# Gate projection in sixteen half visits, thirteen of them by seven products

### What does this kernel compute?

```python
h = rms_norm(x, g_in)
proj = h @ w_in
(a_q, a_k, a_v, a_gate, b_cq, b_ckv, b_kr, b_gate, m_q, m_gate) = jnp.split(proj, points, axis=-1)
...
out_a = swa_sink_attention(qa, ka, va, a_sinks) * jax.nn.silu(a_gate)
out_b = mla_attention(qb_nope, qb_rope, kb_nope, kb_rope, vb) * jax.nn.silu(b_gate)
out_m = memory_cross_attention(qm, km, vm) * jax.nn.silu(m_gate)
mixed = jnp.concatenate([out_a, out_b, out_m], axis=-1)
return x + mixed @ w_o
```

### Which lines change?

The plain gate group is dropped, and all 2048 gate columns go through sixteen half visits of four units. Half visits 0 to 7 cover the first half of the contraction for eight column blocks of 256 and store partial results to HBM; half visits 8 to 15 cover the other half, load the partial results and finish the gates. Half visits 0, 1 and 8 are plain (24 matmuls per unit), the thirteen others use seven products (21 per unit). DVE and ACT build the activation sums during half visits 0 to 2 and 7 to 9; a build now is one DVE sequence of five operations. The weight sums move from DVE to POOL. The work after the last 512-column group (evacuation, its square sum, its two scalings) moves into the rotary key part and the first gate unit. Memory inputs are loaded over several half visits. PSUM banks are given to each half visit in the order in which they come free.

```diff
-G_KV, G_CQ, G_AQ0, G_AQ1, G_MQ, G_GATE0 = 0, 1, 2, 3, 4, 5
-NGROUP = G_GATE0 + 1
+G_KV, G_CQ, G_AQ0, G_AQ1, G_MQ = 0, 1, 2, 3, 4
+NGROUP = G_MQ + 1
 CPG = KT // 2
 CH_KR = NGROUP * CPG
 CH_GATE = CH_KR + 2
-NGV = 6
-CH_MEM = CH_GATE + NGV * CPG
+NGV = 8
+GPV = CPG // 2
+NHV = 2 * NGV
+CH_MEM = CH_GATE + NHV * GPV
 CH_OUT = CH_MEM + 2 * CPG
-NCH = CH_OUT - NGV * CPG
-
-
-NG = 4
-GORDER = ((4, 5, 6, 0, 1, 2, 3, 7),) + (tuple(range(CPG)),) * (NGV - 1)
-BUILDS = (("sums", 0), ("sums", 1), ("sums", 2), ("turn", 0), ("turn", 1), ("turn", 2), ("sums", 3), ("turn", 3))
+NCH = CH_OUT - NHV * GPV
+
+
+NG = GPV
+GATE_PLAIN = (0, 1, NGV)
+G_BUILDS = (("sums", 0), ("sums", 1), ("turn", 0), ("turn", 1), ("sums", 2), ("turn", 2), ("sums", 3), ("turn", 3),
+            ("sums", 4), ("sums", 5), ("turn", 4), ("turn", 5), ("sums", 6), ("turn", 6), ("sums", 7), ("turn", 7))
...
+        kept_before, summed_before, drained_before = [0], [0], [0]
+        for visit in range(NHV):
+            kept, drains = (1, (7, 9)[visit // NGV]) if by_products(visit) else ((4, 0), (0, 4))[visit // NGV]
+            kept_before.append(kept_before[-1] + kept)
+            drained_before.append(drained_before[-1] + drains)
+            summed_before.append(summed_before[-1] + len(gate_outputs(visit)) - 1)
+        G_KEPT, O_SUMMED, O_DRAINED = kept_before[NHV], summed_before[NHV], drained_before[NHV]
...
+        gate_bank, bank_wait = {}, {}
+        free = [(b, (acc_free, TT * NGROUP)) for b in (4, 5, 6, 7, 2, 3)] + [(b, (kr_raw, 1)) for b in (0, 1)]
+        for visit in range(NHV):
+            for p in gate_outputs(visit):
+                gate_bank[visit, p], bank_wait[visit, p] = free.pop(0)
+            free += [(gate_bank[visit, p], gate_freed(visit, p)) for p in gate_outputs(visit)]
...
+                visit, i = gate_unit(n - 2)
+                if i < 2 and 1 <= visit <= NGV:
+                    for q in ((0, 1), (2, 3))[i] if visit <= 2 else ((3, 0), (1, 2))[i]:
+                        store_partial(visit - 1, q)
+                if i in (1, 2) and NGV <= visit < NHV:
+                    load_partial(visit, i - 1)
+                if i == 3 and NGV + 1 <= visit < NHV:
+                    store_gates(visit - 1, 0)
+                if i == 0 and NGV + 2 <= visit:
+                    store_gates(visit - 2, 1)
...
+            for n in range(CH_GATE, CH_MEM):
+                if not by_products(gate_unit(n)[0]):
+                    continue
+                parts = w_raw[:, n % RAW, 0:896].rearrange("p (i n) -> p i n", n=P)
+                t1, w22, w21, t2, t4 = (parts[:, i, :] for i in (0, 3, 4, 5, 6))
+                pool.wait_ge(w_loaded[n % RAW], 16 * (n // RAW + 1))
+                steps.did(g.tensor_tensor(parts[:, 0:3:2, :], parts[:, 2:4, :], parts[:, 1:3, :], ALU.subtract))
+                steps.settle()
+                steps.did(g.tensor_tensor(t2, w22, t1, ALU.subtract))
+                steps.settle()
+                g.tensor_tensor(t4, w21, t2, ALU.subtract).then_inc(z_made, 1)
...
+            evacuate(G_MQ, between=lambda: high(CH_KR + 1))
...
+            def build(u):
+
+                j, x = u % GPV, x_tmp[u]
+                if u == 1:
+                    dve.wait_ge(t_stored, 16 * NPOST)
+                    dve.wait_ge(kr_saved, 16)
+                if u == 2:
+                    dve.wait_ge(g_low, gate_built("turn", 0))
+                if u == 3:
+                    dve.wait_ge(g_low, gate_built("turn", 2))
+                if u >= GPV:
+                    dve.wait_ge(w_used, CH_GATE + (NGV - 1) * GPV + j + 1)
+                do(v.tensor_tensor(x[:], h_hi[:, 2 * u:2 * u + 2, :].bitcast(F32), h_lo[:, 2 * u:2 * u + 2, :].bitcast(F32),
+                                   ALU.add))
+                x11, x21, x12, x22 = (x[:, k, half * HALF:(half + 1) * HALF] for k in range(2) for half in range(2))
+                s1, s2, s4 = (gs[j][:, i, :] for i in range(3))
                 do(v.tensor_tensor(s1, x21, x22, ALU.add))
                 do(v.tensor_tensor(s2, s1, x11, ALU.subtract))
-                v.tensor_tensor(s4, x12, s2, ALU.subtract).then_inc(g_sums, 1)
-                built[0] += 1
-
-            def build_turn(u):
-
-                if u < NG - 1:
-                    whole_x(u, 1)
-                else:
-                    dve.wait_ge(g_sums, BUILDS.index(("sums", u)) + 1)
-                v.tensor_tensor(g_x[:, 1, u % 2 * HALF:(u % 2 + 1) * HALF], x11, x21, ALU.subtract).then_inc(g_sums, 1)
-                built[0] += 1
+                do(v.tensor_tensor(s4, x12, s2, ALU.subtract))
+                v.tensor_tensor(x12, x11, x21, ALU.subtract).then_inc(g_sums, 1)
...
+            low_kr(CH_KR + 1)
+            todo = post(G_MQ)
+            todo[0]()
             low(CH_GATE)
-            for q in range(4):
-                dve.wait_ge(g_stored[q], gate_stores(q, 0))
-            build_turn(0)
-            build_turn(1)
             for n in range(CH_GATE, CH_MEM):
                 visit, i = gate_unit(n)
-                if i == 0 and visit >= 1:
-                    for q in range(3):
-                        gate_add(visit - 1, q)
+                if i == GPV - 1 and by_products(visit) and visit >= NGV:
+                    gate_first(visit)
+                if i == 0 and visit == NGV + 1:
+                    gate_plain(NGV)
                 low(n + 1)
-                if visit >= 1:
-                    gate_finish(visit - 1, i)
-                elif i == 0:
-                    turn_low(0)
-                    dve.wait_ge(g_low, BUILDS.index(("turn", 0)) + 1)
-                    build_turn(2)
-                    turn_low(1)
-                elif i == 1:
-                    turn_low(2)
-                    dve.wait_ge(g_low, BUILDS.index(("turn", 2)) + 1)
-                    dve.wait_ge(kr_saved, 16)
-                    build_sums(3)
-                elif i == 2:
+                if i == GPV - 1 and by_products(visit):
+                    if visit < NGV:
+                        partial_sums(visit)
+                    else:
+                        gate_second(visit)
+                if i == 0 and visit >= 1 and by_products(visit - 1):
+                    if visit <= NGV:
+                        partial_end(visit - 1)
+                    else:
+                        gate_third(visit - 1)
+                if n == CH_GATE:
+                    for step in todo[1:]:
+                        step()
+                if visit == 0 and i in (1, 2):
+                    build(i - 1)
+                if visit == 0 and i == 3:
+                    sums_low(0)
+                if visit == 1:
+                    if i == 0:
+                        sums_low(1)
+                    elif i == 1:
+                        turn_low(0)
+                        build(2)
+                    elif i == 2:
+                        turn_low(1)
+                        sums_low(2)
+                    else:
+                        turn_low(2)
+                if visit == 2 and i == 0:
+                    build(3)
+                if visit == 2 and i == 1:
                     sums_low(3)
-                    build_turn(3)
-                elif i == 3:
                     turn_low(3)
-                if i == GORDER[visit].index(NG - 1) + 1:
-                    gate_partial(visit)
-                if visit == NGV - 1 and i >= 4:
-                    memory_low(i - 4)
-                if n + 2 < CH_MEM:
-                    gate_z(n + 2)
+                if visit == NGV - 1 and i in (1, 2):
+                    build(3 + i)
+                if visit == NGV:
+                    if i < 2:
+                        build(6 + i)
+                    elif i == 2:
+                        sums_low(4)
+                        sums_low(5)
+                    else:
+                        turn_low(4)
+                        turn_low(5)
+                        sums_low(6)
+                if visit == NGV + 1 and i == 0:
+                    turn_low(6)
+                if visit == NGV + 1 and i == 1:
+                    sums_low(7)
+                    turn_low(7)
+                if visit > NGV and i == 0:
+                    gate_scales(visit - 1)
+                if visit > NGV and i == 2:
+                    gate_times(visit - 1)
+                if visit == NHV - 2 and i in (0, 2):
+                    memory_low(i // 2)
+                if visit == NHV - 1 and i == 2:
+                    memory_low(2)
+                    memory_low(3)
             low(CH_MEM + 1)
-            for q in range(4):
-                gate_add(NGV - 1, q)
+            gate_third(NHV - 1)
...
-            token_group(G_GATE0, G_GATE0 * CPG, gates=True)
-
-            pe.wait_ge(g_y, 2)
+
+            pe.wait_ge(acc_free, TT * G_MQ + 2)
...
-                visit, i = gate_unit(n)
-                order, u = GORDER[visit], gate_pair(n)
-                plain_first, last = order[0] >= NG, i == CPG - 1
```

(139 more changed lines are left out.)

431 lines of the change are left out of this document (231 added, 200 removed).

### What does the profiler show before the change?

How to read it: one execution, slowest core, us unless ns; L and a number is a source line. 1 busy time by engine, 2 the same in 40 slices (tenths; PEclk the granted TensorE clock), 3 DMA queues, 4 the chain that set the end, 5 groups by cost and what they waited for, 6 DMA issues and landing times.

```text
span 1446.5 us, 18335 instructions
## 1 busy us (share of the span) xinstructions
PE 1416.9 (98%) x7026; PEld 1170.8 (81%) x7026; DVE 848.2 (59%) x1271; ACT 525.8 (36%) x932; POOL 273.5 (19%) x300
## 2 busy tenths in 40 slices
PE   9999999999999999999999999889999999999998
PEld 8888888888888877888888887756889788877887
DVE  3433241261534547654555958898788877796666
ACT  4560220313013222222224645797558522232221
POOL 1001000200201010000001114210002255454443
PEclk9999999999999999999999999999999999999999
DMA  9531231112121221222228622442003245554445
GB/s 348 233 107 59 102 103 57 43 44 101 58 101 58 102 81 58 80 80 81 70 62 333 198 77 77 110 142 85 1 26 100 66 167 168 175 167 153 158 158 166
DMA packets 66488, 164.76 MB, mean 114 GB/s; under 512 B 7504, under 2 KB 11600, under 8 KB 65136
## 3 DMA queue, kind: packets, MB, share of 16 engines
q1 hardware_dynamic: 55456, 119.04, 25.5%
q0 software_dynamic: 10816, 44.73, 8.5%
q10 hardware_dynamic: 144, 0.02, 0.0%
HBM read 126.53 MB, written 37.23 MB: 113 GB/s over the span
## 4 chain that ended last, share of the span: by engine, by line
PE 83%; DVE 7%; ACT 6%; issue 2%; POOL 1%; DMA 1%; ACTq 0%; DVEq 0%
PE ps L1950 24%; PE ps L1952 24%; PE ps L1951 24%; ACT a_p L1026 3%; PE ps L2240 2%; PE ps L2201 2%; PE ps L2221 1%; PE ps L2207 1%; DVE z_lo L1822 1%; PE ps L2246 1%; ACT b_pT L1045 1%; DVE ss L1644 1%; PE ps L2204 0%; DVE mixed_lo L1818 0%; DMA z<-in_w_out 0%
## 5 line engine op out<-in xcount | busy, mean ns | idle before, releaser
L771 ACT ACTIVATE w_hi<-w_raw 128x1024 fp32r<-128x1024 f32 (+2 forms) x97 | 89.9, 927 | 461.9 <-PE ps L1952 427.0
L1950 PE MATMUL ps<-w_hi,h_hi 128*128 128x512 f32 x640 | 249.0, 389 | 0.2 <-DVE h_lo L1210 0.2
L1951 PE MATMUL ps<-w_lo,h_hi 128*128 128x512 f32 x640 | 249.0, 389 | 0.0
L1952 PE MATMUL ps<-w_hi,h_lo 128*128 128x512 f32 x640 | 249.0, 389 | 0.0
L1192 DVE TENSOR_TENSOR w_lo<-w_raw,w_hi 128x1024 fp32r<-128x1024 f32 x47 | 57.6, 1225 | 281.8 <-ACT w_hi L771 281.6
L1950 PE MATMUL ps<-h_hi,w_hi 128*128 128x512 f32 x416 | 162.4, 390 | 0.5 <-DVE w_rlo L1184 0.5
L1951 PE MATMUL ps<-h_lo,w_hi 128*128 128x512 f32 x416 | 161.9, 389 | 0.0
L1950 PEld LDWEIGHTS ps<-w_hi,h_hi 128*128 128x128 f32 x640 | 120.1, 188 | 25.5 <-issue 0.4
L1952 PEld LDWEIGHTS ps<-w_hi,h_lo 128*128 128x128 f32 x640 | 120.1, 188 | 24.9
L1951 PEld LDWEIGHTS ps<-w_lo,h_hi 128*128 128x128 f32 x640 | 120.1, 188 | 24.8
L1108 ACT ACTIVATE z_hi<-z 128x896 fp32r<-128x896 f32 x64 | 61.1, 954 | 217.5 <-POOL z L752 177.3
(11 more groups left out here) (336 smaller groups left out, 2801.2 us busy)
## 6 DMA issues: line engine op xcount, KB each, us to landing
w_raw<-in_w SPq DMA_DIRECT2D x65, 512.0 KB, 3.5
z<-in_w_out SPq DMA_DIRECT2D x64, 256.0 KB, 2.6
w_raw<-in_w_gate SPq DMA_DIRECT2D x48, 256.0 KB, 2.6
x_nat<-in_x POOLq DMA_DIRECT2D x8, 1024.0 KB, 8.4
gate_s<-gy POOLq DMA_DIRECT2D x32, 256.0 KB, 2.8
xq<-in_xT SPq DMA_DIRECT2D x32, 256.0 KB, 3.4
y_s<-xq SPq DMA_DIRECT2D x32, 256.0 KB, 2.1
xq<-y_s SPq DMA_DIRECT2D x32, 256.0 KB, 3.4
```

The lines of the kernel that those rows point to most:

```text
L771: a.activation(w_hi[:, n % SPLIT, 0:wide], w_raw[:, n % RAW, 0:wide], ACT.Copy).then_inc(hi_ready, 1)
L1950: mm(out, a_hi, b_hi, start=start, stop=False)
L1951: mm(out, a_hi, b_lo, start=False, stop=False)
L1952: return mm(out, a_lo, b_hi, start=False, stop=stop)
```

### How fast was the old version?

| | before |
|---|---|
| time, median of 3 (us) | 1448.75 (1447.72 to 1449.73) |
| profiled execution's own time (us) | 1448.77 |
| its span (us) | 1446.5 |
| granted TensorE clock, share of full | 0.997 |
| PE busy | 1416.9 us, 98% of the span |
| DVE busy | 848.2 us, 59% |
| ACT busy | 525.8 us, 36% |
| POOL busy | 273.5 us, 19% |
| matmul and transpose records | 7026 |
| HBM read, written | 126.53 MB, 37.23 MB |

### What was predicted before the run?

The prediction took TensorE to bound the kernel in the gate stage. From 1448.75 us it subtracted 18.9 for saved matmuls and added 7 for waits, giving 1437 us, range 1430 to 1444 us.

### Faster or slower?

Run time went up by 0.65%.

| | before | after |
|---|---|---|
| time, median (us) | 1448.24 (6 runs, 1447.35 to 1451.62) | 1457.78 (6 runs, 1456.07 to 1461.25) |
| ratio, 95% interval | 1 | 1.0065 (1.0048 to 1.0082) |
| span of the profiled execution (us) | 1446.5 | 1456.7 |
| PE matmul and transpose records | 7026 | 6942 |
| DVE busy, POOL busy (us) | 848.2, 273.5 | 921.4, 390.4 |

The kernel became slower by 0.65%. The 84 matmuls are gone (7026 - 6942 records), so the time is lost in waits. A tile named w_rlo or mw_lo holds the low part of a weight block, ps is PSUM. The first view is TensorE's waits in two windows of the kernel after, 440 to 640 us and 640 to 800 us (who waited, for whom, us in all, times, longest).

The account below looks back on a forecast made before the run.

Parts of the forecast that it names:

- the matmuls saved: In the gate stage, 84 fewer matmuls on TensorE's path at 0.2256 us each, worth 18.9 us.
- the waits: TensorE waiting in the gate stage for low parts delayed by added DVE work, put at 7 us in all.
- The start of the gates: Two scalings, two builds and the store of T make TensorE wait 1.3, 0.4 and 2.4 us, about 4 together.
- a later half visit "fits": After half visits 7 to 9, each needs about 17 us of DVE in visits of 19 us, so only small waits.
- half visits 7 to 9: Four more builds and the first final sums, 19 to 21 us of DVE work per 19 us visit, cost 2 to 3 us.
- The rival named for slower: Bunched sums delay low parts 1.5 us at each of thirteen boundaries, 19.5 us more, about 1456 us; chance of slower 0.04.

### Why was the prediction wrong?

The forecast was 1437 us, faster; measured were 1457.8 us, 0.65% slower than before. Of its two terms the matmuls saved came out as forecast, and the waits did not: put at 7 us, they came to 27.1 us more than before, chiefly because VectorE and GpSimd held each other up.

**The matmuls saved: right.** 84 matmuls of 128x512 at 0.2256 us were to give 18.9 us. The records fell by 84. With most of VectorE's added work left out, the kernel took 1438.3 us and its gate stage was shorter by 14.2 us, which is 84 x 0.2267 = 19.0 less 4.8 us of additional loss. (0.2267 us is the spacing of undisturbed matmuls in the kernel after; what a half visit of four units lost is its length less its matmuls at that spacing.)

**The start of the gates: right in sum.** Two scalings of 4.4 us, two builds of activation sums of about 5.2 and the wait for the store of T (the scaled results of the last 512-column group) were laid out as waits of 1.3, 0.4 and 2.4 us, about 4. The kernel after lost 4.1 us there, in waits of 1.00 and 2.21 us with some 0.27 us each for starting again; the middle wait did not come. VectorE's timeline of the kernel after:

```profile
459.18 4.42 DVE L1497 TENSOR_TENSOR S<-S,rr 128x4096 f32<-128x4096 f32 x1
463.63 4.43 DVE L1501 TENSOR_TENSOR T<-S,row_gains 128x4096 f32<-128x4096 f32 x1
468.09 0.69 DVE L1326 TENSOR_TENSOR w_rlo<-w_raw,w_hi 128x512 fp32r<-128x512 f32 x1
...
476.63 2.29 DVE L1521 TENSOR_TENSOR x_tmp<-h_hi,h_lo 128x2048 f32<-128x2048 f32 x1 [2.15 <-DMA mq_s<-T]
```

The low part at 468.09 comes behind both scalings, and the second build waits 2.15 us for the store. Laid out for one engine alone, this part came out; GpSimd made its first weight sum only at 496 us.

**The step that failed: a later half visit "fits" because VectorE needs 17 of its 19 us.** It priced VectorE by a stretch of the kernel before in which GpSimd was all but idle (2.17 of 50 us), and left out that the change gives GpSimd the weight sums, over the same 19 us. The two hold each other up where VectorE has both inputs in SBUF: on average a weight sum of 128x128 took 1113 ns in the second half instead of 464, and a low part 1266 instead of 1090. In a half visit of the second half such work is about 11 us undisturbed (four low parts of 1.09, three sums of 0.68, scalings of 2.3, multiplications of 2.4) and the sums are four times 1.66 us, 6.6: together 17.7 of 19.0 us, with little freedom of order, since a low part can be made only one unit ahead. In the first half the two-input work is only the four low parts, which fell beside no weight sum, and nothing is lost (0.2 us a half visit). This is the main cause of the slowdown: with the weight sums left out, and all of VectorE's work kept, the kernel took 1443.6 us, 14 us less; half visits 7 to 13 then lost 1.5 us together instead of 14.4. The forecast had allowed 2 to 3 us for half visits 7 to 9 (6.7 lost) and next to nothing for 10 to 13 (7.7 lost).

The kernel before had the price on its own page. In its output projection GpSimd makes weight sums beside VectorE's low parts of the same size:

```profile
L1822 DVE TENSOR_TENSOR z_lo<-z,z_hi 128x896 fp32r<-128x896 f32 x64 | 78.0, 1218 | 32.4 <-ACT z_hi L1108 32.4
L748 POOL TENSOR_TENSOR z<-z 128x256 f32<-128x256 f32 x64 | 59.0, 922 | 169.5 <-DMA z<-in_w_out 169.5
```

The low part took 1218 ns there against 1092 in the gates, and the 128x256 sum 922 ns; undisturbed, a sum of that size took 737 ns in the kernel after.

What the run without weight sums does not separate by itself is the stretch of VectorE's operations from the lateness of the weights; the timelines of one turn put them at 1.73 and 0.59 us. That the place of the two scalings is not the main cause is shown by moving them one unit later: 1456.5 us, most of the waits only changed place.

**A term that was missing: the memory inputs in the last two half visits.** The forecast did not price them. The two half visits lost 9.4 us. The operations on the memory inputs also stand between low parts; VectorE's timeline of the kernel after shows half visit 14:

```profile
758.09 3.10 DVE L1629 TENSOR_TENSOR gy<-gy,rs_row 128x1024 f32<-128x1024 f32 x2
761.12 2.06 DVE L1655 SCALAR_TENSOR_TENSOR m_lo<-mem_raw,cols,m_hi 128x256 fp32r<-128x256 f32 x4
763.10 2.08 DVE L1326 TENSOR_TENSOR w_rlo<-w_raw,w_hi 128x896 fp32r<-128x896 f32 x2
```

The low part at 763.10 is 3.13 us late. At the end, ScalarE's high parts of the last memory inputs wait for the final multiplications (3.43 us idle), and the memory keys begin 2.95 us late:

```profile
791.55 3.31 ACT L927 ACTIVATE m_hi<-mem_raw,cols 128x256 fp32r<-128x256 f32 x8 [3.43 <-DVE g_sigs L1638]
```

4.6 us of the 9.4 stay in the run without weight sums, so that part is not the collision; 4.0 us stay without the finishing of the gates (its scalings and final multiplications), and also 4.0 with most of VectorE's added work left out. Without weight sums and without finishing, the wait at the memory keys is most of it (3.00 and 2.75 us). Which of these operations holds it was not tried.

**The rival named for slower** (bunched sums delay the low parts at every boundary, about 1456 us) had the time nearly right, by coincidence. Such delays came in the second half alone, and not from the bunching: with the sums bunched as before but no weight sums, half visits 10 to 13 lost 0.2 us each.

### What carries over to other kernels?

Before work is moved from VectorE to GpSimd, add up per period the VectorE operations that read both inputs from SBUF and the GpSimd work that reads SBUF, as if one engine did both; here they came to 17.7 of 19.0 us, and a low part could be made only one unit ahead. The price of a moved operation has to be read from a stretch where the other engine is as busy as it will be, not from an idle one; here the output projection of the kernel before was such a stretch. A stage that loses nothing in its first half and 2 us a period in its second, with the same instructions on the suspected engine, points to what else runs there.

### What did the runs show that was not expected?

A wait of TensorE costs more than its idle time. After the 3.13 us wait in half visit 14, TensorE's timeline of the kernel after reads:

```profile
760.72 0.39 PE L2132 MATMUL ps<-h_hi,w_rlo 128*128 128x512 f32 x1
764.24 0.50 PE L2130 MATMUL ps<-h_hi,w_hi 128*128 128x512 f32 x1 [3.13 <-DVE w_rlo L1326]
...
765.69 0.63 PE L2132 MATMUL ps<-gh_all,w_rlo 128*128 128x512 f32 x1
766.11 0.63 PE L2130 MATMUL ps<-gh_all,w_hi 128*128 128x512 f32 x1
```

From 765.3 to 768.7 us the granted clock is 0.50, the lower level of 1.2 GHz, and matmuls start 0.427 us apart instead of 0.227. That is eight matmuls and 1.6 us. In the two 20 us windows that hold such a stretch the granted clock (third column from the end) is 0.91:

```profile
640.00:660.00 20.00, 18.17 (x74) 14.48 (x73) 16.22 (x19) 9.37 (x12) 11.64 (x12) 0.91 0.28 84
...
760.00:780.00 20.00, 16.87 (x67) 13.33 (x67) 17.40 (x24) 8.39 (x12) 9.73 (x10) 0.91 0.47 169
```

These falls came behind waits of 1.83 and 3.13 us, a third behind the 2.95 us one at the memory keys. A wait of 2.21 us at 482 us and those of up to 1.36 us had none; at that same place a fall did follow in the runs without finishing (2.12 us) and without weight sums (2.32 us), so the length of a wait alone does not tell. Each wait also cost about 0.27 us more than its idle time: 0.16 because idle time is counted from the end of the last matmul, 0.39 us after its start, and undisturbed matmuls start 0.227 us apart; and 0.11 because the second matmul starts 0.34 us after the first. So the 15 waits of 18.4 us, with 15 x 0.27 = 4.1 us of restarts and the 3.2 us of the two slow stretches inside the stage, came to some 26 us of time.
